# A decoder layer on eight cores: output transposes moved behind a segment's first product, the first chunk's weight loads reordered, a softmax division woven into the next score chain

**Profile.** The page is one execution under the profiler, slowest core; times in us unless marked ns, Lnnn a source line. Parts: engine busy times, 40 slices in busy tenths (PEclk is TensorE's granted clock), DMA queues, the critical chain, the costliest instruction groups (busy, mean ns, idle before and its releaser), DMA issues.

```text
span 1408.0 us, 28350 instructions; the slowest of 8 cores (1391.5 to 1408.0 us)
## 1 busy us (share of the span) xinstructions
PE 1256.0 (89%) x8997; PEld 719.8 (51%) x8997; DVE 762.1 (54%) x1594; ACT 654.2 (46%) x1489; POOL 116.0 (8%) x297
## 2 busy tenths in 40 slices
PE   1687889899999999988999899999979989969997
PEld 1354555454555545655556465544555545535443
DVE  1355873226566435788422666644548822546644
ACT  3434763115654544577511654452427631455522
POOL 1010110001010000011000010000101100001000
PEclk9998999999999999999999999999979999989999
DMA  9767576863798567731375465455993247457554
GB/s 178 149 116 112 86 109 114 126 120 67 117 160 143 96 147 166 179 69 30 87 137 102 85 98 103 76 113 104 193 205 70 54 83 132 91 96 130 105 109 114
DMA packets 38464, 160.86 MB, mean 114 GB/s; under 512 B 8048, under 2 KB 11120, under 8 KB 30192
## 3 DMA queue, kind: packets, MB, share of 16 engines
q0 software_dynamic: 29648, 127.97, 55.0%
q1 hardware_dynamic: 8672, 31.07, 7.5%
HBM read 277.03 MB, written 13.89 MB: 207 GB/s over the span
## 4 chain that ended last, share of the span: by engine, by line
PE 46%; DVE 20%; issue 11%; ACT 11%; DMA 9%; DVEq 1%; ACTq 0%; POOL 0%; POOLq 0%; SPq 0%
PE ps L452 33%; PE ps L813 7%; DVE B_sb L1496 5%; DVE C_sb L1491 5%; ACT ge L1081 4%; DMA ring<-wmg_t 3%; DVE mx L1351 2%; DVE xl L1348 2%; DMA ring<-wadaT_t 2%; DMA ring<-wcv_t 2%; ACT sg L974 1%; DMA ring<-wq_t 1%; DMA xl<-xin 1%; ACT hT L879 1%; PE ps L642 1%
## 5 line engine op out<-in xcount | busy, mean ns | idle before, releaser
L452 PE MATMUL ps<-hT,ring 128*128 128x512 bf16 (+2 forms) x4544 | 755.2, 324 | 55.2 <-DVE arena L1503 12.0
L452 PEld LDWEIGHTS ps<-hT,ring 128*128 128x128 bf16 x4544 | 412.2, 99 | 373.1 <-issue 113.8
L813 PE MATMUL ps<-ring,arena 128*128 128x512 bf16 x748 | 164.4, 379 | 2.5 <-DMA ring<-wdn_t 1.4
L1448 DVE TENSOR_TENSOR C_sb<-ps,sg 128x512 bf16<-128x512 f32 (+2 forms) x96 | 51.4, 536 | 175.5 <-PE ps L452 173.8
L1081 ACT ACTIVATE ge<-B_sb 128x512 bf16<-128x512 bf16 (+2 forms) x132 | 66.7, 505 | 168.9 <-DVE B_sb L1496 168.8
L1046 ACT ACTIVATE sg<-ps 128x512 bf16<-128x512 f32 (+2 forms) x96 | 45.1, 473 | 197.8 <-PE ps L452 148.1
L452 PE MATMUL ps<-arena,ring 128*128 128x512 bf16 (+2 forms) x768 | 125.8, 317 | 0.0
L1503 DVE TENSOR_TENSOR arena<-ps,ge 128x512 bf16<-128x512 f32 (+2 forms) x132 | 70.7, 536 | 100.7 <-ACT ge L1081 97.3
L813 PEld LDWEIGHTS ps<-ring,arena 128*128 128x128 bf16 x748 | 72.4, 98 | 88.4 <-issue 4.3
L974 ACT ACTIVATE sg<-xl,mneg 128x256 bf16<-128x256 f32 (+1 forms) x256 | 106.8, 490 | 6.1 <-POOL mneg L1631 6.0
L452 PEld LDWEIGHTS ps<-arena,ring 128*128 128x128 bf16 x768 | 70.1, 98 | 48.2
(11 more groups left out here) (141 smaller groups left out, 1107.8 us busy)
## 6 DMA issues: line engine op xcount, KB each, us to landing
ring<-wup_t POOLq DMA_DIRECT2D x66, 512.0 KB, 7.2
ring<-wmg_t POOLq DMA_DIRECT2D x24, 1024.0 KB, 10.4
ring<-wcv_t POOLq DMA_DIRECT2D x24, 768.0 KB, 9.6
ring<-wdn_t POOLq DMA_DIRECT2D x12, 1024.0 KB, 9.7
x<-xin SPq DMA_DIRECT2D x17, 512.0 KB, 14.5
y<-x SPq DMA_DIRECT2D x17, 512.0 KB, 6.4
ring<-wadaT_t POOLq DMA_DIRECT2D x8, 1024.0 KB, 15.9
ring<-wq_t POOLq DMA_DIRECT2D x6, 1024.0 KB, 9.6
```

Of the source, the lines that this page charges most:

```text
L452: ins = e.matmul(ps[:, b, 0:n], lhsT=lhs(kc), rhs=rhs(kc), start=(kc == 0), stop=(kc == 7))
L813: ins = e.matmul(ps[:, tt, 0:512], lhsT=AR[:, jf, tt * 128:(tt + 1) * 128], rhs=wv[:, jf - a, :], start=(jf == 0), stop=(jf == NJF - 1))
```

**Timings so far.**

| what | value |
| --- | --- |
| time, median of 3 runs | 1408.91 us (1407.08 to 1502.28) |
| the profiled execution's own time | 1409.52 us |
| its span, slowest core (all cores) | 1408.0 us (1391.5 to 1408.0) |
| busy, share of the span | PE 89%, DVE 54%, ACT 46%, POOL 8% |
| share of the chain that ended last | PE 46%, DVE 20%, issue 11%, ACT 11%, DMA 9% |
| from issue to landing, wcv load of 768 KB | 9.6 us (median) |
| from issue to landing, adaT load of 1024 KB | 15.9 us (median) |
| conv stages of the slowest core, about | 93 to 228, 573 to 690, 1042 to 1140 us |

**Task.**

```python
h = _rmsnorm(x, norm1_g) * (1.0 + sc1) + sh1
b_gate, c_gate, xa, q, k, v, ga, gb = jnp.split(h @ w_in, cuts, axis=-1)
u = c_gate * xa
uc, new_conv = _causal_conv(u, conv_buf, conv_w)      # width 3
ya = (b_gate * uc) @ w_conv_out
...
# attention: window 128, 4 kv heads, 4 query heads for each
s = jnp.where(valid, q @ k * 64 ** -0.5 - slopes * dist, NEG_INF)
m = jnp.maximum(jnp.max(s, axis=-1, keepdims=True), sink)
p = jnp.exp(s - m)
p = p / (jnp.sum(p, axis=-1, keepdims=True) + jnp.exp(sink - m))
yb = (p @ v) @ w_attn_out
...
mixed = jax.nn.sigmoid(ga) * ya + jax.nn.sigmoid(gb) * yb
```

**Modification.** It does three things. The output transposes of a block stood ahead of the PV of the second unit of the next block; now they stand behind the product C of the first segment that has one, between C and X, while the second to fourth unit of the next block are at their PV, and at the latest behind a product B. The load list of the first chunk is written down by itself: wcv 0, 1, 2, adaT 4, wcv 3, adaT 5, wcv 4, adaT 6, and so on, where it was wcv 0, adaT 4, wcv 1, adaT 5, wcv 2, wcv 3, adaT 6; the adaLN products are tied to given B segments. The division (`divided`) leaves the D of its unit and is issued in the softmax of the next S, between the bias addition and the maximum, but for the last three units of a chunk.

```diff
+ADA_BEHIND = {(2, 0): ("adaT", 4), (3, 1): ("adaT", 5), (4, 0): ("adaT", 6), (5, 1): ("adaT", 7), (6, 1): ("adaG", 0), (7, 0): ("adaG", 1)}
...
-            segs.append([("c1", j, gi)] + ([late] if late else []))
+            segs.append([("c1", j, gi), ("cX", j, gi)] + ([late] if late else []))
...
+        if 2 <= k < nstep - 1 and att[k - 2][1] == 1 and att[k - 2][0] > 0:
+            turn = att[k - 2][0] - 1
+        last_chance = 2 <= k < nstep - 1 and att[k - 2][1] == 3
         for seg in here:
-            out += seg
+            for item in seg:
+                out.append(item)
+                if turn is not None and (item[0] == "c1" or (last_chance and item[0] == "B")):
+                    out.append(("oT", turn))
+                    turn = None
         if 2 <= k < nstep - 1:
-            qb, hk = att[k - 2]
-            if hk == 1 and qb > 0:
-                out.append(("oT", qb - 1))
-            out.append(("PV", qb, hk))
-        if adas and here and here[-1][0][0] == "B" and here[-1][0][2] == 1:
-            out.append(adas.pop(0))
+            out.append(("PV",) + att[k - 2])
+        for seg in here:
+            if ci == 0 and seg[0][0] == "B" and seg[0][1:] in ADA_BEHIND:
+                out.append(ADA_BEHIND[seg[0][1:]])
...
-        for item in order_conv(ci):
-            if item[0] == "c1" and item[2] == 0:
-                out.append(("wcv", ci, item[1]))
-            if item[0] in ("adaT", "adaG"):
-                out.append(item)
+        ada = list(ADA_BEHIND.values()) if ci == 0 else []
+        for j in range(8):
+            out.append(("wcv", ci, j))
+            if ada and j >= 2:
+                out.append(ada.pop(0))
...
+                    elif item[0] == "cX":
+                        j, gi = item[1:]
+                        g0, n, kind = groups[gi]
+                        wv = wview(KOF[("wcv", ci, j)], 3072, "p (k t n) -> p k t n", k=8, t=3)
                         take(3)
...
-            def softmax(ci, qb, hk):
+            def softmax(ci, qb, hk, divide):
...
                                 op=ALU.add).then_inc(S["dve_S"], tick("dve_S", ci, qb, hk))
+                if divide:
+                    divided(ci, *divide)
                 e.wait_ge(S["dve_S"], at("dve_S", ci, qb, hk))
...
                 e.reciprocal(out=rc[sl][:], in_=rc[sl][:]).then_inc(S["dve_rc"], tick("dve_rc", ci, qb, hk))
+
+            def divided(ci, qb, hk):
...
                     elif item[0] == "D":
                         attended(ci, *item[1:])
+                        if item[1:] in attention_units(ci)[-3:]:
+                            divided(ci, *item[1:])
+                        else:
+                            divide = item[1:]
```

More of the change, by code:

```diff
@@ L122, in order_conv @@
         for gi in range(2):
-            segs.append([("c1", j, gi)] + ([late] if late else []))
+            segs.append([("c1", j, gi), ("cX", j, gi)] + ([late] if late else []))
             segs.append([("B", j, gi)])
             late = ("U", j, gi)
-    adas = [("adaT", u) for u in range(4, 8)] + [("adaG", u) for u in range(2)] if ci == 0 else []
     out = []
@@ L144, in order_conv @@
         done = want
+        if 2 <= k < nstep - 1 and att[k - 2][1] == 1 and att[k - 2][0] > 0:
+            turn = att[k - 2][0] - 1
+        last_chance = 2 <= k < nstep - 1 and att[k - 2][1] == 3
         for seg in here:
-            out += seg
-        if 2 <= k < nstep - 1:
-            qb, hk = att[k - 2]
-            if hk == 1 and qb > 0:
-                out.append(("oT", qb - 1))
-            out.append(("PV", qb, hk))
-        if adas and here and here[-1][0][0] == "B" and here[-1][0][2] == 1:
-            out.append(adas.pop(0))
+            for item in seg:
+                out.append(item)
+                if turn is not None and (item[0] == "c1" or (last_chance and item[0] == "B")):
+                    out.append(("oT", turn))
+                    turn = None
+        if 2 <= k < nstep - 1:
+            out.append(("PV",) + att[k - 2])
+        for seg in here:
+            if ci == 0 and seg[0][0] == "B" and seg[0][1:] in ADA_BEHIND:
+                out.append(ADA_BEHIND[seg[0][1:]])
     out.append(late)
     out.append(("oT", att[-1][0]))
-    assert not adas
+    assert turn is None
     return out
@@ L1367, in attended @@
                 e.reciprocal(out=rc[sl][:], in_=rc[sl][:]).then_inc(S["dve_rc"], tick("dve_rc", ci, qb, hk))
+            def divided(ci, qb, hk):
+                sl = hk % 2
+                po = ps[:, 5, 0:260].rearrange("p (h d) -> p h d", d=65)
                 e.wait_ge(S["dve_rc"], at("dve_rc", ci, qb, hk))
@@ L1377, in conv_stage @@
                     sample_norm()
+                divide = None
                 for item in order_conv(ci):
                     if item[0] == "S":
-                        softmax(ci, *item[1:])
+                        softmax(ci, *item[1:], divide)
+                        divide = None
                     elif item[0] == "D":
                         attended(ci, *item[1:])
+                        if item[1:] in attention_units(ci)[-3:]:
+                            divided(ci, *item[1:])
+                        else:
+                            divide = item[1:]
                     elif item[0] == "sT":
```

**Effect.** The kernel now needs 0.94% less time.

The changed kernel takes 1395.55 us (median of 4 runs, 1394.61 to 1397.3) where the kernel before takes 1409.88 on the same chip. The ratio is 0.9906, with a 95% interval of 0.9886 to 0.9927. In some executions of either kernel the cores of a die show a lower granted clock and the time is some per cent longer (1502.28 us was one); the medians given here are over all executions, the ratios leave such ones out, so the two can differ by 2 to 3 us. The profiled execution took 1397.3 us, its slowest core 1395.1 (all cores 1378.9 to 1395.1).

What follows compares the result with a forecast made beforehand. In the conv stages TensorE and VectorE were taken to pace each other, so neither's saving counts in full. 1408.9 less 9 (output transposes), 5 (loads) and 1 (division) gave 1394 us, range 1380 to 1408.

Steps and rivals of the forecast that it cites:

- The loads: Conv loads: the 10.5 us wait for the second load goes, less 5 us lost at adaT 6 and merge weights; net 5 us gained.
- a new stall of 5 us at the adaLN load 6: adaT 6 needs conv load 3's columns, is used about 9 us after it, takes 15.9 us to land; 5 us lost.
- The output transposes: Conv stages: moved behind product C, the copy out of bank 4 is hidden under product X; 9 us gained.
- The step that failed: Of TensorE's 16.3 us waiting for the bank 4 copy nearly all goes; 9 us counted, VectorE being almost as full.
- The division: VectorE's softmax chain: weaving closes gaps, but the values product waits for a later division; 1 us gained net.
- The sum of VectorE's closed gaps: Weaving removes two VectorE gaps, 0.34 us for each of 55 units, at most 19 us of its time.
- The other side: Values product waits for the division, 8.0 us before; it ends about 1.2 us later, felt by TensorE in short-segment steps.
- its strongest way to a slower kernel: Later division costs TensorE about 1 us in some 25 short steps, freed waits become that one, adaT 6 stalls 7: 1412 us.

**Why the time was forecast right, though two of its three terms were not.**

The forecast was 1394 us, between 1380 and 1408; the kernel took 1395.55, 0.94% less than before. It was a sum of three gains.

**The loads, forecast at 5 us net, gave 6.6, and are the main cause.** With the new load order alone (and the adaLN products at their new places, which no run tells apart from it) the kernel took 1397.91 us, ratio 0.9953 (0.9937 to 0.9969), and the first conv stage fell from 137.4 to 130.2 us while the others stayed. The mechanism was as forecast: the second conv load lay on the columns of the first, was issued at 103.0 us when that one was used up, and left TensorE idle for 10.5 us (7.5 to 10.7 on the eight cores), with VectorE busy for only 2.7 and ScalarE for 1.1 of them. Now three loads go out before the stage. The forecast of 5 us lies in the interval of what was measured (4.4 to 8.9 us), but two sizes in it were off. It had a new stall of 5 us at the adaLN load 6, taking it to land 15.9 us after its issue and to be used 9 us after its columns come free. On the slowest core of the changed kernel it was used 12.9 us after its issue and had landed:

```profile
145.19 0.57 POOL L1641 DMA_DIRECT2D ring<-wadaT_t  x1 [0.36 <-issue]
```

```profile
158.07 0.95 PE L491 MATMUL ps<-scT,ring 128*128 128x32 bf16 x32
```

It cost nothing there and at most 1.1 us on the other cores; TensorE waited for a conv load behind another adaLN load instead, for 3.0 us. And the forecast left out that TensorE ran at the 1.2 GHz level for 5 us behind the old stall, a clock of 0.50 from 113 to 118 us, which went with it. How much of the 6.6 us is this clock was not told apart.

**The output transposes, forecast at 9 us, gave 3.0.** With them alone moved the kernel took 1403.36 us, ratio 0.9979 (0.9969 to 0.9989). The step that failed is the one from a named wait of TensorE to time. It was said that nearly all of the 16.3 us of waits for ScalarE's copy would go, and 9 of them count. In the second stage this wait fell only from 6.6 to 4.1 us, the wait for the division grew from 5.0 to 6.6, and the stage stayed at 116.6 to 116.7 us on cores at a whole clock. VectorE waited there for TensorE and ScalarE for 6.8 us before and 7.0 after: it set the pace, so TensorE came earlier only to wait for it. The gain lies in the first and third stages, 3.1 and 1.4 us in the medians of the cores, where VectorE had waited for TensorE for 28.3 and 19.1 us (core 3) and so had slack; there the two waits together fell by 3.2 and 1.3 us.

**The division, forecast at 1 us gained, depends on what stands beside it.** The sum of VectorE's closed gaps was right: 0.34 us for each of 21 units is 7.1 us a stage, and 6.9 were found in the second one. The other side was sized too small. From the start of the reciprocal to the end of the division it is 1.72 us instead of 0.70, and the values product waits for it. Woven in alone it made the kernel slower, 1414.54 us, ratio 1.0077 (1.005 to 1.0104): TensorE waited 9.1 us for the division and 5.9 for the copy in the second stage, VectorE's waits for TensorE grew from 6.8 to 17.3 us, and the stage took 120.3 us, of which by an estimate from other cores some 1.6 are a loss of clock. The forecast had named such a cost of the later division as its strongest way to a slower kernel, at 1412 us for the whole change. It did not come about for the whole. With the moved transposes beside it the wait for the copy is down to 1.0 us in that stage, and VectorE's waits for TensorE come to 11.7 us: 4.9 more than before against 6.9 saved, and 114.6 us on cores at a whole clock. But nine cores of 16 lost clock there and took 116.5 us or more, and the whole change and the same without the woven division took 1394.11 and 1394.62 us on one chip, which can't be told apart. So the division gave nothing that was measured, and without the other part it cost 8 to 11 us.

That the time came out within 2 us of the forecast is in part luck. The error of 1.6 us in the loads and that of 6.0 in the transposes have opposite signs, but do not cancel: the measured parts, 6.6 and 3.0, come to 9.6 us where 15 were forecast. The kernel with both of them took 10.0 us less by its ratio on one chip and 11.8 on the other (0.9916), and the whole change 13.3 by its ratio (0.9906, so 10.3 to 16.1 by its interval) and 12.5 on the other chip (0.9911). These differences of 2 to 4 us are within the intervals, and no part of the change can be shown to own them.

**What to carry to other kernels.**

Before a prefetch order is changed, look for the stretch where all engines are idle at once: a wait there counted almost in full here, and the slow clock behind it went with it. Where two engines pace each other, a wait of one is worth only what the other can use, so look at the time that the other itself waits for the first. Where that was 6.8 of 116.6 us, 2.5 us less of one wait gave nothing; where it was 28.3 of 137 or 19.1 of 88 us, the saved wait counted almost in full. Weaving an instruction into another's chain saves its gaps, but look at who waits for its result: a division that ended 1 us later turned 7 us of saved VectorE time into 3.7 us lost in one stage, until another wait of the same engine was taken away. And look at the clock of each core before a stage's time is read: a core that lost it once in the stage took 1.5 to 2 us longer.

**What the runs showed of the hardware.**

A VectorE instruction that waits for the one before starts 0.10 us after its end, and one that doesn't starts about 0.08 us ahead of it when that one is a long one (567.02 + 1.22 = 568.24, and the division starts at 568.16), so a dependent pair costs 0.18 us more here. The Trainium skill, "VectorE: DVE Perf Modes", section "The DRAIN you can't avoid", says that a semaphore between chained operations costs nothing extra, by eight copies that took the same 13.88 us with one behind each and with one behind the last alone. In this kernel both instructions, the one that starts late and the one that starts early, stand behind one that signals a semaphore, so the signal alone does not make the 0.18 us; they differ in that the late one waits for what the one before it has written. No run here took that wait away with the order kept.

TensorE's granted clock fell to 0.50 not only in a full stop of 10 us, and stayed there for 5 us of work behind it, but also behind two stretches of 2 us in which it was busy for 0.90 and 0.77 us, around a wait of 2.3 us, and that on nine cores and not on the other seven with the same program and the same gap. In the kernel before, three of eight cores at 0.99 took 1.5 to 1.7 us longer for the second conv stage than the five at 1.00.
